# Stick-breaking sums from split softplus tiles, single-pass matmuls, with the later tiles' sum on TensorE

## The edit

The softplus of every tile of a unit is kept (`spf`, one stretch for each head), not four rotating buffers. ScalarE writes its fp32r rounding (`sph`, the high half), VectorE the rest, in place (`spl`, the low half). TensorE multiplies each half by fp32r copies of `ntri` and `neg`, which ScalarE makes once. GpSimd's running sum `us` goes: for tile jj TensorE multiplies `neg` by the halves of every tile before it. The matmuls of a head thus become 20 fp32r ones, of 128 columns 8, of 256 columns 6, of 384 columns 4 and of 512 columns 2, in place of 7 f32 ones (14 instructions). The diff, without declarations of tiles and semaphores:

```diff
+        def part(tile, s):
+            jj, h = divmod(s, 2)
+            return tile[:, h, jj * (jj + 1) // 2 * P:(jj + 1) * (jj + 2) // 2 * P]
...
 # GpSimd
-            for it in range(4):
-                for s in range(6):
-                    j, h = 3 - s // 2, s % 2
-                    e, u = es[:, s % 4, :], us[:, h, :]
-                    pool.wait_ge(sbs["tri"], 8 * it + s + 1)
-                    if j < 3:
-                        pool.wait_ge(sbs["u"], 6 * it + s - 1)
-                        nc.gpsimd.tensor_tensor(u[:, (j + 1) * P:], u[:, (j + 1) * P:], e[:, P:(TT - j) * P], ALU.add)
-                    nc.gpsimd.tensor_copy(u[:, j * P:(j + 1) * P], e[:, 0:P]).then_inc(sbs["u"], 1)
...
 # ScalarE
             project(0, 0)
+            nc.scalar.copy(minus[:, :], kf[:, K_NEG:K_NEG + 2 * P]).then_inc(k_set, 1)
...
+                def high(s):
+                    act.wait_ge(Z["sp"], base + s + 1)
+                    nc.scalar.copy(part(sph, s), part(spf, s)).then_inc(Z["hi"], 1)
...
                     if odd and jj >= 1:
                         weight(2 * jj - 2)
                         weight(2 * jj - 1)
+                    if odd and jj < TT:
+                        high(2 * jj)
+                        high(2 * jj + 1)
...
 # VectorE
                 def low(s):
                     w = (s // 2 + 1) * P
                     dve.wait_ge(Z["z"], base + s + 1)
-                    wait(dve, Z["tri"], base + s - 3)
-                    wait(dve, Z["u"], 6 * u + s - 3 if s >= 4 else 6 * (u - 1) + min(s + 5, 6))
-                    nc.vector.tensor_scalar(es[:, s % 4, :w], zb[s % 4][:, :w], CLAMP, None, ALU.min).then_inc(Z["min"], 1)
+                    wait(dve, Z["tri"], base)
+                    nc.vector.tensor_scalar(part(spf, s), zb[s % 4][:, :w], CLAMP, None, ALU.min).then_inc(Z["min"], 1)
 
                 def softplus(s):
                     w = (s // 2 + 1) * P
                     dve.wait_ge(Z["ln"], base + s + 1)
-                    nc.vector.tensor_tensor(es[:, s % 4, :w], zb[s % 4][:, :w], es[:, s % 4, :w], ALU.max).then_inc(Z["sp"], 1)
+                    nc.vector.tensor_tensor(part(spf, s), zb[s % 4][:, :w], part(spf, s), ALU.max).then_inc(Z["sp"], 1)
+                    if s % 2 == 0:
+                        return
+                    for e in (s - 1, s):
+                        dve.wait_ge(Z["hi"], base + e + 1)
+                        nc.vector.tensor_tensor(part(spl, e), part(spf, e), part(sph, e).bitcast(F32),
+                                                ALU.subtract).then_inc(Z["lo"], 1)
...
 # TensorE
                 def tri(s):
                     j, h = 3 - s // 2, s % 2
                     w = (TT - j) * P
-                    pe.wait_ge(Z["sp"], base + s + 1)
-                    mm = nc.tensor.matmul(zb[s % 4][:, :w], ntri, es[:, s % 4, :w], start=False, stop=(j == 3),
-                                          skip_group_check=True)
-                    if j < 3:
-                        pe.wait_ge(Z["u"], 6 * u + s - 1)
-                        mm = nc.tensor.matmul(zb[s % 4][:, P:w], neg, us[:, h, (j + 1) * P:], start=False, stop=True,
-                                              skip_group_check=True)
+                    pe.wait_ge(Z["lo"], base + s + 1)
+                    for e in range(s, -1, -2):
+                        for half in (sph, spl):
+                            mm = nc.tensor.matmul(zb[s % 4][:, (s - e) // 2 * P:w], ntri_r if e == s else neg_r, part(half, e),
+                                                  start=False, stop=(e < 2 and half is spl), skip_group_check=True)
                     mm.then_inc(Z["tri"], 1)
```

More of the change, by code:

```diff
@@ L63 @@
 NPAR = NROWS + 352
+SPW = TT * (TT + 1) // 2 * P
 def build(nc, t, out):
@@ L116, in build @@
         sm = sb("sm", [P, 64], F32)
+        minus = sb("minus", [P, 2 * P], F32R)
         ffn_at = next_byte[0]
@@ L176, in build @@
         vns = at("vns", [P, 2, TT, P], F32, 42)
-        es = sb("es", [P, 4, S], F32, ffn_at)
+        spf = sb("spf", [P, 2, SPW], F32, ffn_at)
+        spl = sb("spl", [P, 2, SPW], F32R, ffn_at)
+        sph = at("sph", [P, 2, SPW], F32R, 62)
         aws = at("aws", [P, 2, S], F32, 50)
-        us = sb("us", [P, 2, S], F32, ffn_at + 8192)
         sgs = at("sgs", [P, S], F32, 56)
@@ L227, in build @@
         b_vt, b_vn = sem("b_vt"), sem("b_vn")
-        sbs = {n: sem("sb_" + n) for n in ("z", "min", "e", "ln", "sp", "tri", "a", "u", "pv")}
+        sbs = {n: sem("sb_" + n) for n in ("z", "min", "e", "ln", "sp", "hi", "lo", "tri", "a", "pv")}
         dfs = {n: sem("df_" + n) for n in ("sq", "ss", "ln", "r", "n", "o1", "o2", "qg")}
@@ L236, in build @@
         maskq, maskt, identb = kb[:, 0:P], kb[:, P:2 * P], kb[:, NB16 - P:NB16]
+        neg_r, ntri_r = minus[:, 0:P], minus[:, P:2 * P]
         eps, one = sm[:, 0:1], ones[:, 0:1]
@@ L697, in leftover @@
                     project(jobs[0] + j)
-        hpair = [es[:, 0, :], es[:, 1, :]]
+        hpair = [spf[:, 0, :S], spf[:, 1, :S]]
         def sel(h):
@@ L1062, in soft @@
                 def soft(s):
-                    w = (s // 2 + 1) * P
-                    e = es[:, s % 4, :w]
+                    e = part(spf, s)
                     act.wait_ge(Z["min"], base + s + 1)
@@ L1790, in _ @@
                 pe.wait_ge(po_free, J0["sb"] + 4 * u + 2)
+                if u == 0:
+                    pe.wait_ge(k_set, 3)
                 def z(jj):
```

## The program it belongs to

```python
def _stick_breaking(q, k, v):            # per block of 128 queries
    z = einsum('bhqd,bhkd->bhqk', qb, kf) / sqrt(d)
    mask = spos[None, :] < tpos[:, None]                     # strictly causal
    log_1m = where(mask, log_sigmoid(-z), 0.0)               # = -softplus(z)
    rem = cumsum(log_1m, axis=3, reverse=True) - log_1m      # sum over later keys
    a = where(mask, exp(log_sigmoid(z) + rem), 0.0)
    return einsum('bhqk,bhkd->bhqd', a, vf)
```

## The kernel as it stood

| What | Value |
| --- | --- |
| median of three runs | 1581.24 us |
| profiled execution, its own time | 1579.19 us |
| its span | 1577.4 us |
| busy over the span: PE, DVE, ACT, POOL | 95%, 59%, 43%, 7% |
| chain that ended last: PE, DVE, ACT, issue | 83%, 8%, 5%, 2% |
| stick-breaking units, together | 1262 to 1408 us, 146 us |
| second unit alone, 1300.5 to 1337.0 | PE busy 35.88 us of 36.50, DVE 16.19, ACT 19.21, POOL 3.81 |
| granted PE clock in all four units | 1.00 |

### Profiler output for the unedited kernel

One profiled execution on the slowest core, in us unless ns is written; L12 is line 12 of the kernel. 1 busy time (PEld: TensorE's weight loads), 2 busy tenths in 40 slices (PEclk: granted clock), 3 DMA queues, 4 the chain that ended last, 5 costly groups with the idle time before them and its releaser, 6 DMA issues.

```text
span 1577.4 us, 20131 instructions
## 1 busy us (share of the span) xinstructions
PE 1503.1 (95%) x7120; PEld 1172.5 (74%) x7120; DVE 931.2 (59%) x1361; ACT 671.4 (43%) x1083; POOL 109.4 (7%) x127
## 2 busy tenths in 40 slices
PE   5988999999999999999989999999999799999998
PEld 5766677888888887766768888888887566667767
DVE  6668667777774335644545777777343544445662
ACT  6433344444443224444444444444222345555561
POOL 1269300000000000000000000000000010000000
PEclk9999999999999999999999999999999899999999
DMA  6544122233223222111112223223322111111221
GB/s 232 187 160 174 41 80 94 93 97 102 93 98 110 92 96 71 54 54 54 54 33 101 93 93 106 93 93 108 105 97 76 62 54 54 57 64 54 67 94 54
DMA packets 38146, 141.85 MB, mean 90 GB/s; under 512 B 4356, under 2 KB 4612, under 8 KB 38088
## 3 DMA queue, kind: packets, MB, share of 16 engines
q1 hardware_dynamic: 36936, 138.98, 26.1%
q10 hardware_dynamic: 1152, 2.10, 0.3%
HBM read 138.97 MB, written 2.10 MB: 89 GB/s over the span
## 4 chain that ended last, share of the span: by engine, by line
PE 83%; DVE 8%; ACT 5%; issue 2%; POOL 1%; DMA 1%; SPq 0%; ACTq 0%; DVEq 0%
PE ps L339 17%; PE ps L341 17%; PE ps L340 17%; PE ps L355 7%; PE ps L357 6%; PE ps L356 6%; PE ps L520 2%; DVE wl L273 2%; PE ps L590 1%; DVE rbc L436 1%; PE ps L578 1%; ACT wh L267 1%; PE ps L1806 1%; PE ps L1796 1%; POOL aw L810 1%
## 5 line engine op out<-in xcount | busy, mean ns | idle before, releaser
L267 ACT CAST wh<-raw 128x1024 fp32r<-128x1024 f32 (+1 forms) x213 | 234.2, 1100 | 301.6 <-PE ps L341 247.5
L273 DVE TENSOR_TENSOR wl<-raw,wh 128x1024 fp32r<-128x1024 f32 (+1 forms) x213 | 275.1, 1291 | 130.4 <-ACT wh L267 130.1
L339 PE MATMUL ps<-xh,wh 128*128 128x512 f32 x728 | 286.3, 393 | 9.4 <-DVE xl L1412 7.8
L341 PE MATMUL ps<-xh,wl 128*128 128x512 f32 x728 | 284.0, 390 | 0.0
L340 PE MATMUL ps<-xl,wh 128*128 128x512 f32 x728 | 284.0, 390 | 0.0
L355 PE MATMUL ps<-xh,wh 128*128 128x512 f32 x448 | 192.8, 430 | 2.5 <-DVE wl L273 2.5
L357 PE MATMUL ps<-xh,wl 128*128 128x512 f32 x448 | 177.7, 397 | 0.0
L356 PE MATMUL ps<-xl,wh 128*128 128x512 f32 x448 | 177.1, 395 | 0.0
L339 PEld LDWEIGHTS ps<-xh,wh 128*128 128x128 f32 x728 | 137.1, 188 | 43.4 <-issue 8.6
L340 PEld LDWEIGHTS ps<-xl,wh 128*128 128x128 f32 x728 | 137.3, 189 | 28.6 <-issue 0.5
L341 PEld LDWEIGHTS ps<-xh,wl 128*128 128x128 f32 x728 | 137.1, 188 | 28.4
(11 more groups left out here) (264 smaller groups left out, 2180.7 us busy)
## 6 DMA issues: line engine op xcount, KB each, us to landing
raw<-w_a_f SPq DMA_DIRECT2D x44, 512.0 KB, 3.2
raw<-w_b_f SPq DMA_DIRECT2D x44, 512.0 KB, 3.2
aw<-w_ada SPq DMA_DIRECT2D x24, 512.0 KB, 5.6
raw<-w_a_f SPq DMA_DIRECT2D x16, 704.0 KB, 4.0
raw<-w_b_f SPq DMA_DIRECT2D x16, 704.0 KB, 4.0
raw<-w_b_pair SPq DMA_DIRECT2D x18, 512.0 KB, 3.3
raw<-w_sb SPq DMA_DIRECT2D x16, 512.0 KB, 3.2
raw<-w_df SPq DMA_DIRECT2D x16, 512.0 KB, 3.3
```

The costliest lines, as they stand in the source:

```text
L267: nc.scalar.copy(wh[:, s, :width], raw[:, s, :width]).then_inc(w_hi, 1)
L273: nc.vector.tensor_tensor(wl[:, s, :width], raw[:, s, :width], wh[:, s, :width].bitcast(F32), ALU.subtract).then_inc(w_lo, 1)
L339: nc.tensor.matmul(dst, a, h(k), start=(k == 0), stop=False)
L341: mm = nc.tensor.matmul(dst, b, h(k), start=False, stop=(k == total - 1))
```

## Expected

TensorE was taken to bound the four stick-breaking units. Its cheaper matmuls would save 6 to 9.5 us in all, less 1 to 2 us lost to the longer chain, giving 1575 us, range 1571 to 1581.

## On the chip

Change in run time: -0.18%.

The changed kernel takes 1578.52 us against 1581.6 us before (medians of 21 runs each): a ratio of 0.9982, 95% interval 0.9976 to 0.9988, so 1.9 to 3.8 us faster. 1575 us had been forecast, a gain of 6.

A forecast was written before the change was run, and what follows sets the result against it.

The forecast's parts named there:

- What sets the pace: In the four stick-breaking units TensorE bounds, busy 35.88 of 36.50 us in the second; dropping GpSimd's part should not move the end.
- What the single-pass matmuls save: TensorE's triangle matmuls, f32 to fp32r: 3.5 us a head falls to 2.3 or 2.7, saving 6 to 9.5 us in all.
- The upper end: Triangle matmuls, all at the 512-column fp32r rate of 0.057 us per 128 columns: 2.3 us a head, saving 1.2.
- the lower end: Triangle matmuls, narrow fp32r ones no closer than 0.11 us at 128 columns: 2.7 us a head, saving 0.8.
- What the longer chain loses: High and low steps before the triangle, VectorE waiting for ScalarE's two table loads, mostly covered by projections: 1 to 2 us lost.
- The ways to the other side: Two rivals against a gain: late high and low steps (about 1584 us), slow 128-column matmuls (1581 us); slower by over 0.2%: 0.12.
- TensorE waiting at two or more triangles of each unit: Strongest rival: late high and low steps cost TensorE some 2.5 us a unit, about 1584 us; no separate chance given.
- fp32r matmuls of 128 columns at twice 0.11 us: Lesser rival, in the triangles: narrow fp32r matmuls cost double, leaving no gain, 1581 us; no separate chance given.

## Looking back

### Why the prediction was right about the direction and wrong about the size

The change makes the kernel 3.1 us faster, where 6 had been forecast: the single-pass matmuls save 5.4 us of TensorE's work and not 7.75, and a stretch of half clock (granted clock 0.50, the lower of TensorE's two levels) in the first of the four units, which was not in the sum, takes some 2 us of what is left.

**What sets the pace: right, with one small exception.** TensorE was taken to set the pace of the stick-breaking units, and GpSimd's running sum to be worth nothing. TensorE is busy 36.49 us of 37.11 in the second unit before and 35.11 of 36.07 after. None of its waits before was for GpSimd, whose part in these units is now zero. In the first unit, though, TensorE waits for VectorE, and there two of VectorE's operations took 0.90 and 1.30 us beside GpSimd and 0.75 and 1.22 without it. Counted from the unit's first matmul, TensorE reaches that wait 0.4 us earlier after, thanks to its shorter triangles, but the wait ends only 0.25 us earlier, when VectorE is done. So that gain comes by VectorE's shorter operations, as far as the traces tell; GpSimd's part was not tested alone.

**What the single-pass matmuls save: the mis-sized term.** 0.8 to 1.2 us a head was forecast, 6 to 9.5 us for eight, and the sum went by the middle, 7.75. The upper end assumed that narrow fp32r matmuls keep the rate of the wide ones; the lower end priced each of 128 columns at 0.11 us. The lower end was near the truth. A pair of 128 columns (high and low half) costs 0.06 and 0.11 us, 0.17 together, where the rate of 512 columns would give 0.11. To measure the term without TensorE's waits, both kernels were run with ten throw-away matmuls in the first unit's wait and with ScalarE's SiLU one step later. The second unit, then without idle time on TensorE, takes 36.44 us in the kernel before and 35.08 in the changed one. That is 1.36 us for two heads, 0.68 a head, and four times 1.36 is 5.4 us, just under the lower end of 6. By triangle it is 0.03, 0.37, 0.52 and 0.48 us, where the forecast's own rates give 0.21, 0.62, 0.80 and 0.75 at the upper end and 0, 0.41, 0.59 and 0.54 at the lower. The first triangle, where every matmul is 128 columns wide, gains next to nothing.

**What the longer chain loses: right in amount by luck, wrong in place.** 1 to 2 us was allowed for the high and low steps and for ScalarE's two table loads. Measured, about 1.1 of the 5.4 us went in waits: 4.3 us are left from the first unit to the end when the half clock is kept away. But TensorE never waited for the new low half. In units 2 and 3 the second triangle gets 0.36 us shorter, and the value product behind it waits 0.3 us longer, 0.96 us and not 0.62, for weights that ScalarE computes behind a SiLU between two table loads. That wait was in the kernel before already. The Trainium skill, "ScalarE activation tables: per-element evaluation and per-set limits", section "What a function is on this engine", puts functions of different sets one table load of 1283 ns apart. The trace agrees: 1.28 us each, twice a unit.

**What was not in the sum: the half clock.** It is the other half of the miss. In the first unit TensorE waits some 2.5 us for VectorE, before and after. In the profile before, the granted clock stays at 1.00 behind that wait. In both profiles of the changed kernel it falls to 0.50, and the unit takes 40.72 and 39.34 us; with ten throw-away matmuls in the wait it takes 37.86 at full clock. That is 2.9 and 1.5 us lost in these two executions, and 2.1 to 2.5 us by the times: with the wait filled, the changed kernel stands at 0.9966 of the kernel before, without at 0.9982 and 0.9979. The kernel before shows no gain from the same filling (0.9998, interval 0.9989 to 1.0006). So without the half clock the change is worth 4.3 us by the traces and 5.1 by the times (0.9998 to 0.9966), two figures that agree within the intervals, and with it 3.1.

**The ways to the other side.** TensorE waiting at two or more triangles of each unit, with 1584 us, did not come: no wait for the low half is among its waits. Nor did fp32r matmuls of 128 columns at twice 0.11 us: they cost 0.06 to 0.12.

What stays open: why the clock falls after a wait of 2.62 us and not after one of 2.46 us, with a shorter triangle ahead of it. Two profiles of the changed kernel and one of the kernel before are too few to say how often it does in either. The Trainium skill, "TensorE: Matmul & The Clock Gate", section "What's actually happening", says that the gate's timing runs free of the kernel's start. The two drops fit that: one is under way when the wait ends, the other begins about 1 us into the work behind it.

### What to carry to other kernels

Work taken off the engine that sets the pace is worth what is left after the next thing it waits for: look in the timeline, step by step, at what already ends a wait behind each saving. Price narrow matmuls by a narrow row, not by the rate of wide ones. A wait of TensorE that is nearly the same in two kernels can still cost more in one of them, through the clock behind it; throw-away matmuls in the gap show whether it does.

### What the runs showed of the hardware

Behind a wait of 2.62 us the granted clock fell to 0.50 in both profiles of the changed kernel, for 40.72 - 37.86 = 2.9 us of lost time in one execution and 39.34 - 37.86 = 1.5 in the other, while behind 2.46 us in the profile before it stayed at 1.00. With ten matmuls in the wait it stayed at 1.00 in three of three profiles of the changed kernel. Why the clock falls behind the one wait and not the other was not shown.

A first fp32r matmul of 128 columns behind a wider one cost 0.06 us from its start to the next; the second cost 0.11. Four of them in a row took 0.40 us, and four f32 instructions of 128 columns 0.36 to the start of the next matmul.

The distance to the next start does not hold all that the last instruction of a group costs. Four f32 instructions took 1.21 us to the next matmul (1331.71 to 1332.92) and cost 1.51 by their spacing; the first fp32r matmul behind them took 0.52 us to its next (1332.92 to 1333.44), where behind the fp32r group it took 0.28 (1336.97 to 1337.25). So two kernels are compared up to a step that both share.

In the first unit VectorE and GpSimd were both slower while they overlapped: 0.90 and 1.30 us for two operations that took VectorE 0.75 and 1.22 without GpSimd, and 0.75 for a copy that took GpSimd 0.29 elsewhere. Not every overlap cost something: a maximum over 512 columns (1287.23 us) took its usual 0.69 beside GpSimd. What sets the two apart was not tested.
